# VectorE's later residual updates and take matrices move from the opening of an expert into its first four steps

## The chip, the core and the metric

The kernel runs on one core of a Trainium2 chip. Its engines are TensorE (PE in the rows; PEld is its loading of weights), VectorE (DVE), ScalarE (ACT), GpSimd (POOL) and SyncE (SP, which here only issues copies); the copies run on 16 DMA engines. Each engine works through a program of its own, and they wait for each other at semaphores. The metric is the device time of one execution in microseconds.

## What is computed

A decoder trunk of two layers over 256 tokens of width 1024, in fp32: each layer is a token mixer (three kinds of attention heads) and a channel mixer, each behind an RMS norm and added to the residual. The channel mixer of layer 0 is dense. That of layer 1, where the change lies, picks two of eight experts for each token:

```
def _swiglu(u, w_gate, w_up, w_down):
    hid = silu(u @ w_gate) * (u @ w_up)
    return hid @ w_down

def _moe(u, router_w, w_gate, w_up, w_down):
    logits = u @ router_w
    top_val, top_idx = lax.top_k(logits, 2)
    gates = softmax(top_val)
    combine = sum(one_hot(top_idx, 8) * gates[..., None], axis=-2)
    return sum(combine[..., e:e+1] * _swiglu(u, w_gate[e], w_up[e], w_down[e]) for e in range(8))
```

`w_gate` and `w_up` are 1024 x 2816 for each expert, `w_down` is 2816 x 1024.

## The kernel before

**Splitting.** To keep fp32 accuracy every operand of a product is split in two: ScalarE writes a rounded copy (`w_high`, line 562), VectorE the rest (`w_low`, line 895: `raw` minus `w_high`), and TensorE does three matmuls for each product (lines 1398 to 1400). Weights come in units of 128 x 2048 (1 MB). For each unit SyncE issues the copy into one of nine slots of `raw` when VectorE's split of an earlier unit is done, ScalarE makes `w_high`, VectorE makes `w_low` (below: a split), TensorE uses both. There are three slots for split units, so ScalarE may write unit u+3 when TensorE has used unit u.

**Steps of an expert.** The 2816 hidden columns are done in 11 steps of 256, numbered 0 to 10 here, each with two units of gate and up weights and one of down weights: 33 units for each expert. TensorE's order is: `turn` of step k (it transposes `hidden`, line 1637), the two gate/up units of step k+1, the down unit of step k, `turn` of step k+1, and so on. ScalarE gives `gated` (the silu, line 751) and `hid_high` (line 755). VectorE's order in step k (`step` in `ffn_steps`) is: split of the first gate/up unit of step k+1; the product `hidden` (`mul`, line 1177: `gated` times the up part), for which the turn of step k waits; split of the second gate/up unit; `hid_low` (line 1182); split of the down unit.

**Change of experts.** The tokens of an expert are gathered by matmuls with a 0/1 matrix `take` (`gather`, in the last step but one of the expert before), their results are put back by four pairs of scatter matmuls with `give`, the turned matrix (lines 1749 and 1750), which write banks 4, 1, 3 and 7 of PSUM. VectorE then does four residual updates, `resid_part` 0 to 3 (line 1301): `resid` plus gate times a bank. It also writes the two halves of `take` for the next expert (`make_take`, line 1284), which it may do when TensorE has turned the present ones. The gather of the next expert waits for them.

Step 0 of an expert stands in `opening` (line 1303): `mul`, the splits of the second gate/up unit of step 1 and of the down unit of step 0, update 0 of the expert before, `hid_low`. Behind it, at the end of `expert`, come the updates 1 to 3:

```
                        opening(n + 1, base + FFN_UNITS, lambda: resid_part(e, n, 0))
                    for m in range(1, 4):
                        resid_part(e, n, m)
```

Then the loop over experts jumps back, and `ffn_steps` of the next expert begins with `begun`, which makes the takes, and runs steps 1 to 8 in a loop of four turns with two steps each, then the steps 9 and 10 written out. Expert 0 has an opening without updates ahead of the loop, expert 7 is written out behind it. What stands in a row on one engine runs in that order; nothing reorders it.

Of the kernel before, what the change touches and what calls it, by code (L numbers as in the profile page):

```python
# [19 lines left out]
F32 = mybir.dt.float32  # L20
# [15 lines left out]
def hybrid_trunk(nc, x, mix_norm, w_in, forget_bias, head_norm, w_out, ffn_norm,  # L36
# [35 lines left out]
    with ctx:  # L72
# [819 lines left out]
        def _(dve):  # L892
# [197 lines left out]
            def mix(layer):  # L1090
# [74 lines left out]
                    split_block(times + 2, 2, 0)  # L1165
                split_block(times + 2, 2, 1)

            def ffn_steps(base, first_step, blocks, split0, begun, x_part, following):

                def unit_low(i, number, slot):  # L1170
                    low(slot, number, (split0 + i) % SPLITS)

                def mul(count):
                    dve.wait_ge(activated, count + 1)
                    if not isinstance(count, int) or count:
                        dve.wait_ge(hid_turned, count)
                    dve.tensor_tensor(hidden[:, 0:blocks, :], gated[:, 0:blocks, :], psum[:, 0:blocks, 256:512],  # L1177
                                      ALU.mult).then_inc(hidden_done, 1)

                def hid(count):  # L1180
                    dve.wait_ge(hid_high_done, count + 1)
                    dve.tensor_tensor(hid_low[:, :, 0:blocks * P],  # L1182
                                      bank(2)[:, 0:2 * blocks * P].rearrange("p (c s) -> p c s", c=2),
                                      hid_high[:, :, 0:blocks * P].bitcast(F32), ALU.subtract
                                      ).then_inc(hid_low_done, 1)

                def step(number, count, ring):
                    unit_low(2, number + 3, ring[0])
                    mul(count)
                    unit_low(3, number + 4, ring[1])  # L1190
                    hid(count)
                    unit_low(4, number + 5, ring[2])

                if blocks > 1:
                    mul(first_step)
                    unit_low(3, base + 3, RING_A[1])
                    hid(first_step)
                    unit_low(4, base + 4, RING_A[2])
                begun()
                with dve.Fori(0, PAIRS - 1) as it:  # L1200
                    step(base + it * 6 + 2, first_step + it * 2 + 1, RING_B)
                    step(base + it * 6 + 5, first_step + it * 2 + 2, RING_A)
                step(base + 3 * (STEPS - 2) - 1, first_step + STEPS - 2, RING_B)
                number, count = base + 3 * (STEPS - 1) - 1, first_step + STEPS - 1
                if blocks > 1 or not following:
                    unit_low(2, number + 3, LAST)
                    mul(count)
                    x_part()
                    hid(count)
                    if following:  # L1210
                        following(0)
                else:

                    following(0)
                    mul(count)
                    x_part()
                    unit_low(3, number + 4, LAST)
                    hid(count)
                    following(1)

            def nothing():
                pass

            mix(0)
# [1 line left out]
            dve.wait_ge(router_high_done, 1)  # L1226
            dve.tensor_tensor(small_low[:, :, :], small_raw[:, :, :], small_high[:, :, :].bitcast(F32),
                              ALU.subtract).then_inc(router_low_done, 1)
            ffn_steps(DENSE_BASE, 0, TB, DENSE_BASE % SPLITS, nothing, nothing, lambda i: mix_low(1, i))
            mix(1)  # L1230
            for t in range(TB):
# [44 lines left out]
            def experts(number):  # L1276
                unit0 = MOE_BASE + number * EXPERTS * FFN_UNITS
                split0 = unit0 % SPLITS
                n0 = number * EXPERTS

                def make_take(e):

                    for t in range(TB):
                        dve.tensor_scalar(take[:, t, 0:slots], iota_row[:, 0:slots], rank[:, t, bass.ds(e, 1)],
                                          chosen[:, t, bass.ds(e, 1)], ALU.is_equal, ALU.mult
                                          ).then_inc(take_done, 1)

                def low_x(n):
                    for b, g in enumerate((1, 3)):
                        dve.wait_ge(x_high_done, n * 2 + (b + 1))  # L1290
                        dve.tensor_tensor(act_low[:, 4 * b:4 * b + 4, 0:P],
                                          bank(g).rearrange("p (k s) -> p k s", k=4),
                                          act_high[:, 4 * b:4 * b + 4, 0:P].bitcast(F32), ALU.subtract
                                          ).then_inc(x_low_done, 1)

                def resid_part(e, n, m):

                    half, t, g = SCATTER[m]
                    dve.wait_ge(scattered, n * 4 + (m + 1))
                    r = resid[:, t, half * HALF:(half + 1) * HALF]  # L1300
                    dve.scalar_tensor_tensor(r, bank(g), gate[:, t, bass.ds(e, 1)], r, ALU.mult, ALU.add)  # L1301

                def opening(n, base, between=None):

                    count = STEPS + n * STEPS
                    dve.wait_ge(activated, count + 1)
                    dve.wait_ge(hid_turned, count)
                    dve.tensor_tensor(hidden[:, 0:1, :], gated[:, 0:1, :], psum[:, 0:1, 256:512],
                                      ALU.mult).then_inc(hidden_done, 1)
                    low(RING_A[1], base + 3, (split0 + 3) % SPLITS)  # L1310
                    low(RING_A[2], base + 4, (split0 + 4) % SPLITS)
                    if between:
                        between()
                    dve.wait_ge(hid_high_done, count + 1)
                    dve.tensor_tensor(hid_low[:, :, 0:P], bank(2)[:, 0:2 * P].rearrange("p (c s) -> p c s", c=2),
                                      hid_high[:, :, 0:P].bitcast(F32), ALU.subtract).then_inc(hid_low_done, 1)

                def expert(e, n, base, last):
                    def begun():
                        if not last:  # L1320
                            dve.wait_ge(take_turned, n + 1)
                            make_take(e + 1)

                    def x_part():
                        if not last:
                            low_x(n + 1)

                    def following(i):
                        at = i if i else -1
                        low((*FIRST, RING_A[0])[i], base + (FFN_UNITS + at), (split0 + at) % SPLITS)  # L1330

                    ffn_steps(base, STEPS + n * STEPS, 1, split0, begun, x_part, None if last else following)
                    if not last:
                        following(2)
                    for half in range(2):
                        hs = slice(half * HALF, (half + 1) * HALF)
                        dve.wait_ge(y_high_done, n * 2 + (half + 1))
                        dve.tensor_tensor(y_low[:, hs], bank(4 + half), y_high[:, hs].bitcast(F32), ALU.subtract
                                          ).then_inc(y_low_done, 1)
                    if last:  # L1340
                        resid_part(e, n, 0)
                    else:
                        opening(n + 1, base + FFN_UNITS, lambda: resid_part(e, n, 0))
                    for m in range(1, 4):
                        resid_part(e, n, m)

                if number:

                    chain(dve.tensor_scalar(rank[:, :, :], rank[:, :, :], -float(slots), None, ALU.add))
                    for i, slot in enumerate((*FIRST, RING_A[0])):  # L1350
                        low(slot, unit0 + i, (split0 + i) % SPLITS)
                make_take(0)
                if not number:
                    mix_low(1, MIX_UNITS + 1)
                    mix_low(1, MIX_UNITS + 2)
                low_x(n0)
                opening(n0, unit0)
                with dve.Fori(0, EXPERTS - 1) as e:
                    expert(e, e + n0, unit0 + e * FFN_UNITS, False)
                expert(EXPERTS - 1, n0 + EXPERTS - 1, unit0 + (EXPERTS - 1) * FFN_UNITS, True)  # L1360
# [430 lines left out]
```

## Time and profile before

| | us |
|---|---|
| median of 3 runs | 1319.64 (1319.1 to 1320.58) |
| the profiled execution | 1320.88 |
| its span, first to last instruction | 1319.1 |
| TensorE busy (matmuls) | 1266.5 |
| VectorE busy | 993.1 |
| ScalarE busy | 818.4 |
| weight splits on VectorE, 329 of 2292 ns | 752.6 |
| residual updates behind experts, 32 of 741 ns | 22.3 |
| take matrices, 16 of 338 ns | 4.7 |

The profile is of one execution, from which all durations come; the median is of other runs. Busy times are sums over the span and overlap each other. The matmuls are pipelined, so a busy TensorE is not one at its peak; where TensorE waits is read from its list of waits and from the starts of its matmuls. The experts run from about 522 us to the end. VectorE's operations overlap a little at their ends, so the time from one start to the next (below: a slot) is shorter than the duration printed.

### The profile page before, as it was taken

How to read it: one execution, taken by the hardware profiler on the slowest of the kernel's cores; microseconds unless marked ns; L12 is line 12 of the kernel's file. 1: busy time of each engine (PE TensorE's matmuls, PEld its weight loads, DVE VectorE, ACT ScalarE, POOL GpSimd, SP SyncE). 2: the span in 40 equal slices, each digit the busy share in tenths (PEclk: the TensorE clock that was granted, in tenths of full speed). 3: DMA queues.
4: the chain of work that ended last, by engine and by line, in shares of the span. 5: the costliest groups of instructions: out<-in, count | busy, mean ns of one | idle time of the engine just before them, and what ended most of it. 6: DMA issues, size and time to landing. Idle time of an engine off the chain costs nothing.

```text
span 1319.1 us, 18639 instructions
## 1 busy us (share of the span) xinstructions
PE 1266.5 (96%) x6328; PEld 1062.3 (81%) x6328; DVE 993.1 (75%) x952; ACT 818.4 (62%) x815; POOL 55.9 (4%) x98
## 2 busy tenths in 40 slices
PE   8998999999899889999999999999999999999996
PEld 7997778888689877888788788788788788788785
DVE  5757554444555666988988988988998988988986
ACT  4475444444346544777777777777777777777774
POOL 5100100000200100000000000000000000000000
PEclk9999999999899988999999999999999999999999
DMA  9842155557453243999999999999999999998991
GB/s 323 260 125 92 64 192 191 184 182 247 135 189 100 96 144 96 368 350 329 363 357 325 364 360 321 361 366 317 364 366 315 360 366 311 361 366 282 350 366 47
DMA packets 265867, 351.37 MB, mean 266 GB/s; under 512 B 11748, under 2 KB 230884, under 8 KB 265828
## 3 DMA queue, kind: packets, MB, share of 16 engines
q1 hardware_dynamic: 264820, 347.19, 78.4%
q0 software_dynamic: 1008, 3.67, 0.9%
q8 instruction: 24, 0.39, 0.1%
q14 instruction: 15, 0.12, 0.0%
HBM read 349.77 MB, written 1.05 MB: 266 GB/s over the span
## 4 chain that ended last, share of the span: by engine, by line
PE 86%; DVE 8%; issue 2%; ACT 2%; DMA 0%; POOL 0%; DVEq 0%; POOLq 0%; ACTq 0%
PE psum L1398 26%; PE psum L1400 26%; PE psum L1399 25%; DVE w_low L895 3%; PE psum L1637 2%; DVE resid L1301 1%; PE psum L1528 1%; PE psum L1425 1%; PE psum L1381 1%; PE psum L1717 1%; PE psum L1718 1%; PE psum L1727 1%; DVE rows L906 0%; DMA gain<-in_mix_norm 0%; PE psum L1463 0%
## 5 line engine op out<-in xcount | busy, mean ns | idle before, releaser
L895 DVE TENSOR_TENSOR w_low<-raw,w_high 128x2048 fp32r<-128x2048 f32 x329 | 752.6, 2292 | 174.1 <-ACT w_high L562 173.7
L562 ACT ACTIVATE w_high<-raw 128x2048 fp32r<-128x2048 f32 x329 | 628.9, 1914 | 129.2 <-PE psum L1400 128.8
L1398 PE MATMUL psum<-w_high,act_high 128*128 128x512 f32 x1008 | 406.1, 403 | 4.8 <-DVE act_low L913 3.3
L1400 PE MATMUL psum<-w_high,act_low 128*128 128x512 f32 x1008 | 396.1, 393 | 0.0
L1399 PE MATMUL psum<-w_low,act_high 128*128 128x512 f32 x1008 | 395.7, 393 | 0.0
L1398 PEld LDWEIGHTS psum<-w_high,act_high 128*128 128x128 f32 x1008 | 191.0, 190 | 44.0 <-DVE act_low L913 3.8
L1400 PEld LDWEIGHTS psum<-w_high,act_low 128*128 128x128 f32 x1008 | 190.8, 189 | 41.4
L1399 PEld LDWEIGHTS psum<-w_low,act_high 128*128 128x128 f32 x1008 | 191.4, 190 | 36.8
L1398 PE MATMUL psum<-w_high,hid_high 128*128 128x512 f32 x440 | 172.6, 392 | 2.5 <-DVE hid_low L1182 2.5
L1400 PE MATMUL psum<-w_high,hid_low 128*128 128x512 f32 x440 | 171.7, 390 | 0.0
L1399 PE MATMUL psum<-w_low,hid_high 128*128 128x512 f32 x440 | 171.3, 389 | 0.0
L755 ACT ACTIVATE hid_high<-psum 128x256 fp32r<-128x256 f32 (+1 forms) x99 | 40.4, 408 | 111.3 <-PE psum L1637 110.8
L751 ACT ACTIVATE gated<-psum 128x256 f32<-128x256 f32 (+1 forms) x99 | 40.5, 409 | 106.0 <-PE psum L1400 106.0
L1398 PEld LDWEIGHTS psum<-w_high,hid_high 128*128 128x128 f32 x440 | 82.6, 188 | 19.6 <-issue 2.9
L1400 PEld LDWEIGHTS psum<-w_high,hid_low 128*128 128x128 f32 x440 | 82.6, 188 | 17.2
L1399 PEld LDWEIGHTS psum<-w_low,hid_high 128*128 128x128 f32 x440 | 82.6, 188 | 16.6
L1398 PE MATMUL psum<-act_high,w_high 128*128 128x256 f32 x256 | 73.9, 289 | 0.0
L1400 PE MATMUL psum<-act_high,w_low 128*128 128x256 f32 x256 | 72.4, 283 | 0.0
L1399 PE MATMUL psum<-act_low,w_high 128*128 128x256 f32 x256 | 72.4, 283 | 0.0
L1182 DVE TENSOR_TENSOR hid_low<-psum,hid_high 128x256 fp32r<-128x256 f32 (+1 forms) x91 | 41.0, 451 | 28.2 <-ACT hid_high L755 28.2
L1177 DVE TENSOR_TENSOR hidden<-gated,psum 128x256 f32<-128x256 f32 (+1 forms) x91 | 40.6, 446 | 21.4 <-ACT gated L751 21.4
L1637 PE MATMUL psum<-ident,hidden 128*128 128x128 f32 x220 | 40.6, 274 | 10.7 <-DVE hidden L1177 9.7
(211 smaller groups left out, 932.0 us busy)
## 6 DMA issues: line engine op xcount, KB each, us to landing
raw<-in_moe_w_gate SPq DMA_DIRECT2D x176, 512.0 KB, 5.6
raw<-in_moe_w_up SPq DMA_DIRECT2D x176, 512.0 KB, 7.3
raw<-in_moe_w_down SPq DMA_DIRECT2D x88, 1024.0 KB, 7.4
raw<-in_w_in SPq DMA_DIRECT2D x24, 1024.0 KB, 9.0
raw<-in_dense_w_gate SPq DMA_DIRECT2D x22, 512.0 KB, 4.0
raw<-in_dense_w_up SPq DMA_DIRECT2D x22, 512.0 KB, 4.9
raw<-in_dense_w_down SPq DMA_DIRECT2D x11, 1024.0 KB, 4.9
raw<-in_w_out SPq DMA_DIRECT2D x8, 1024.0 KB, 5.6
```

What stands on the lines that cost most here:

```text
L562: act.activation(w_high[:, split, :], raw[:, slot, :], ACT.Copy).then_inc(high_done, 1)
L751: act.activation(gated[:, 0:blocks, :], psum[:, 0:blocks, 0:256], ACT.Silu).then_inc(activated, 1)
L755: act.activation(hid_high[:, :, 0:blocks * P], bank(2)[:, 0:2 * blocks * P] .rearrange("p (c s) -> p c s", c=2), ACT.Copy).then_inc(hid_hi ...
L895: dve.tensor_tensor(w_low[:, split, :], raw[:, slot, :], w_high[:, split, :].bitcast(F32), ALU.subtract).then_inc(low_done, 1)
L1177: dve.tensor_tensor(hidden[:, 0:blocks, :], gated[:, 0:blocks, :], psum[:, 0:blocks, 256:512], ALU.mult).then_inc(hidden_done, 1)
L1182: dve.tensor_tensor(hid_low[:, :, 0:blocks * P], bank(2)[:, 0:2 * blocks * P].rearrange("p (c s) -> p c s", c=2), hid_high[:, :, 0:blocks ...
L1301: dve.scalar_tensor_tensor(r, bank(g), gate[:, t, bass.ds(e, 1)], r, ALU.mult, ALU.add)
L1381: ins = pe.transpose(bank(first_bank + 2 * t + j)[:, k * P:(k + 1) * P], rows[:, t, (4 * j + k) * P:(4 * j + k + 1) * P], ident[:, :])
L1398: pe.matmul(dst, lhs_high, rhs_high, start=first, stop=False)
L1399: pe.matmul(dst, lhs_high, rhs_low, start=False, stop=False)
L1400: return pe.matmul(dst, lhs_low, rhs_high, start=False, stop=last)
L1637: ins = pe.transpose(bank(2)[:, d0:d0 + P], hidden[:, t, c * P:(c + 1) * P], ident[:, :])
```

## The change

The helpers `mul`, `hid` and `step` move out of `ffn_steps`, and `step` can call a function behind its last split. `opening` now holds steps 0 to 4 of an expert, written out, and calls `spares(m)`: update 0 stands where it stood, update 1 behind the last split of step 1, update 2 behind that of step 2, update 3 behind that of step 3. The inner loop keeps two turns (steps 5 to 8) in the experts; the jump back of the expert loop and the takes behind it now come after step 4. The dense layer runs the same instructions in the same order, and the last expert keeps its four updates in a row. No instruction is added or removed in what is executed, but for the loops' own.

```
+            def opening(base, first_step, blocks, split0, spares):
...
+                mul(blocks, first_step)
+                unit_low(3, base + 3, RING_A[1])
...
+                unit_low(4, base + 4, RING_A[2])
+                spares(0)
+                hid(blocks, first_step)
+                for it in range(2):
+                    step(base + it * 6 + 2, first_step + it * 2 + 1, RING_B, blocks, split0, lambda: spares(2 * it + 1))
+                    step(base + it * 6 + 5, first_step + it * 2 + 2, RING_A, blocks, split0, lambda: spares(2 * it + 2))
...
+            def step(number, count, ring, blocks, split0, spare=None):
+                low(ring[0], number + 3, (split0 + 2) % SPLITS)
+                mul(blocks, count)
+                low(ring[1], number + 4, (split0 + 3) % SPLITS)
+                hid(blocks, count)
+                low(ring[2], number + 5, (split0 + 4) % SPLITS)
+                if spare:
+                    spare()
...
                 begun()
-                with dve.Fori(0, PAIRS - 1) as it:
...
+                with dve.Fori(0 if blocks > 1 else 2, PAIRS - 1) as it:
...
                     if last:
-                        resid_part(e, n, 0)
+                        for m in range(4):
+                            resid_part(e, n, m)
                     else:
-                        opening(n + 1, base + FFN_UNITS, lambda: resid_part(e, n, 0))
-                    for m in range(1, 4):
-                        resid_part(e, n, m)
+                        opening(base + FFN_UNITS, STEPS + (n + 1) * STEPS, 1, split0,
+                                lambda m: resid_part(e, n, m) if m < 4 else None)
```

The order of VectorE's program shows it at two places (`ISA` and `REGISTER_ALU` are register work of its sequencer). The first is the end of the opening at a change of experts, from update 0 on. Before:

```order
L1301 SCALAR_TENSOR_TENSOR resid<-psum,gate,resid 128x512
L1315 TENSOR_TENSOR hid_low<-psum,hid_high 128x2x128
L1299 REGISTER_ALU
L1301 ISA
L1301 SCALAR_TENSOR_TENSOR resid<-psum,gate,resid 128x512
L1299 REGISTER_ALU
L1301 SCALAR_TENSOR_TENSOR resid<-psum,gate,resid 128x512
L1299 REGISTER_ALU
L1301 SCALAR_TENSOR_TENSOR resid<-psum,gate,resid 128x512
L1358 REGISTER_ALU
L1358 COMPARE_AND_BRANCH
```

After, from the same update (now line 1317) on VectorE:

```order
L1317 SCALAR_TENSOR_TENSOR resid<-psum,gate,resid 128x512
L1195 TENSOR_TENSOR hid_low<-psum,hid_high 128x2x128
L894 REGISTER_ALU
L895 TENSOR_TENSOR w_low<-raw,w_high 128x2048
L1187 REGISTER_ALU
L1190 TENSOR_TENSOR hidden<-gated,psum 128x256
```

Behind `hid_low` of step 0 the first split of step 1 and the product `hidden` follow at once; the three updates and the jump back have left this place.

The second place is the passage from step 1 to step 2 on VectorE, from the split of the down unit on. Before:

```order
L895 TENSOR_TENSOR w_low<-raw,w_high 128x2048
L894 REGISTER_ALU
L895 TENSOR_TENSOR w_low<-raw,w_high 128x2048
L1174 REGISTER_ALU
L1177 TENSOR_TENSOR hidden<-gated,psum 128x256
```

After, on the same engine and in the same place:

```order
L895 TENSOR_TENSOR w_low<-raw,w_high 128x2048
L1315 REGISTER_ALU
L1317 ISA
L1317 SCALAR_TENSOR_TENSOR resid<-psum,gate,resid 128x512
L894 REGISTER_ALU
L895 TENSOR_TENSOR w_low<-raw,w_high 128x2048
L1187 REGISTER_ALU
L1190 TENSOR_TENSOR hidden<-gated,psum 128x256
```

An update stands between the down split of a step and the first split of the next; steps 2 to 3 and 3 to 4 read the same. Behind step 4 the takes stand in this place, after the jump back. From the loop's first row to its jump the body of VectorE's expert loop has 77 rows of the program before and 113 after; TensorE's has 236 in both.

## Rows read from the trace of the kernel before

**Rows 1.** The page: busy time by engine, and the chain that ended last.

```profile
PE 1266.5 (96%) x6328; PEld 1062.3 (81%) x6328; DVE 993.1 (75%) x952; ACT 818.4 (62%) x815; POOL 55.9 (4%) x98
...
PE 86%; DVE 8%; issue 2%; ACT 2%; DMA 0%; POOL 0%; DVEq 0%; POOLq 0%; ACTq 0%
```

**Rows 2.** TensorE's waits, 620 to 1216: us in total, times, longest.

```profile
PE psum L1637 <- DVE hidden L1177: 7.6, 6, 1.3
```

**Rows 3.** VectorE in order of time, into expert 3: start, us, instruction [idle before].

```profile
822.59 0.74 DVE L1301 SCALAR_TENSOR_TENSOR resid<-psum,gate,resid 128x512 f32<-128x512 f32 x1
823.25 0.41 DVE L1315 TENSOR_TENSOR hid_low<-psum,hid_high 128x256 fp32r<-128x256 f32 x1
823.59 2.06 DVE L1301 SCALAR_TENSOR_TENSOR resid<-psum,gate,resid 128x512 f32<-128x512 f32 x3
825.56 0.59 DVE L1284 TENSOR_SCALAR take<-iota_row,rank,chosen 128x128 fp32r<-128x128 f32 x2
826.08 2.28 DVE L895 TENSOR_TENSOR w_low<-raw,w_high 128x2048 fp32r<-128x2048 f32 x1
828.28 0.41 DVE L1177 TENSOR_TENSOR hidden<-gated,psum 128x256 f32<-128x256 f32 x1
```

**Rows 4.** TensorE in order of time there, around the turn of step 1.

```profile
827.08 0.39 PE L1400 MATMUL psum<-w_high,hid_low 128*128 128x512 f32 x1
828.74 0.44 PE L1637 MATMUL psum<-ident,hidden 128*128 128x128 f32 x2 [1.27 <-DVE hidden L1177]
829.03 0.49 PE L1398 MATMUL psum<-w_high,act_high 128*128 128x512 f32 x1
```

**Rows 5.** TensorE in order of time, expert 0, around the turn of step 1.

```profile
530.46 0.39 PE L1400 MATMUL psum<-w_high,hid_low 128*128 128x512 f32 x1
530.70 0.38 PE L1637 MATMUL psum<-ident,hidden 128*128 128x128 f32 x2
530.83 0.48 PE L1398 MATMUL psum<-w_high,act_high 128*128 128x512 f32 x1
```

**Rows 6.** TensorE in order of time, expert 7, around the turn of step 1.

```profile
1224.74 0.39 PE L1400 MATMUL psum<-w_high,hid_low 128*128 128x512 f32 x1
1225.80 0.44 PE L1637 MATMUL psum<-ident,hidden 128*128 128x128 f32 x2 [0.67 <-DVE hidden L1177]
1225.99 0.49 PE L1398 MATMUL psum<-w_high,act_high 128*128 128x512 f32 x1
```

**Rows 7.** ScalarE in order of time, into expert 3: first unit of step 2, and `gated`.

```profile
822.07 1.92 ACT L562 ACTIVATE w_high<-raw 128x2048 fp32r<-128x2048 f32 x1 [1.99 <-PE psum L1400]
824.92 0.39 ACT L751 ACTIVATE gated<-psum 128x256 f32<-128x256 f32 x1 [0.93 <-PE psum L1400]
```

**Rows 8.** VectorE in order of time, expert 3, from the down split of step 2.

```profile
839.97 2.29 DVE L895 TENSOR_TENSOR w_low<-raw,w_high 128x2048 fp32r<-128x2048 f32 x1 [0.32 <-ACT w_high L562]
842.47 2.29 DVE L895 TENSOR_TENSOR w_low<-raw,w_high 128x2048 fp32r<-128x2048 f32 x1 [0.21 <-ACT w_high L562]
844.68 0.41 DVE L1177 TENSOR_TENSOR hidden<-gated,psum 128x256 f32<-128x256 f32 x1
845.59 2.29 DVE L895 TENSOR_TENSOR w_low<-raw,w_high 128x2048 fp32r<-128x2048 f32 x1 [0.50 <-ACT w_high L562]
```

**Rows 9.** TensorE's weight loads of two turns that follow each other, expert 3.

```profile
837.10 0.37 PEld L1637 LDWEIGHTS psum<-ident,hidden 128*128 128x128 f32 x2
...
845.53 0.37 PEld L1637 LDWEIGHTS psum<-ident,hidden 128*128 128x128 f32 x2
```

**Rows 10.** A window of a steady step: us, busy by engine, clock, DMA share, GB/s.

```profile
837.30:845.70 8.40, 8.40 (x39) 6.93 (x38) 7.37 (x6) 6.30 (x5) 0.00 (x0) 1.00 1.07 367
```

**Rows 11.** All queues, 720 to 1200 (MB, share); copies of down units (us to landing).

```profile
q1 hardware_dynamic: 126929, 167.11, 102.6%
...
raw<-in_moe_w_down SPq DMA_DIRECT2D x53, 1024.0 KB, 7.7
```

**Rows 12.** SyncE's waits for gate/up units, 620 to 1216.

```profile
SPq L370 <- DVE w_low L895: 283.2, 125, 5.1
```

More of the change, by code:

```diff
@@ L1166, in mix, with unit_low, mul, hid @@
                 split_block(times + 2, 2, 1)
+            def opening(base, first_step, blocks, split0, spares):
+                def unit_low(i, number, slot):
+                    low(slot, number, (split0 + i) % SPLITS)
+                mul(blocks, first_step)
+                unit_low(3, base + 3, RING_A[1])
+                if blocks > 1:
+                    hid(blocks, first_step)
+                    unit_low(4, base + 4, RING_A[2])
+                    return
+                unit_low(4, base + 4, RING_A[2])
+                spares(0)
+                hid(blocks, first_step)
+                for it in range(2):
+                    step(base + it * 6 + 2, first_step + it * 2 + 1, RING_B, blocks, split0, lambda: spares(2 * it + 1))
+                    step(base + it * 6 + 5, first_step + it * 2 + 2, RING_A, blocks, split0, lambda: spares(2 * it + 2))
+            def mul(blocks, count):
+                dve.wait_ge(activated, count + 1)
+                if not isinstance(count, int) or count:
+                    dve.wait_ge(hid_turned, count)
+                dve.tensor_tensor(hidden[:, 0:blocks, :], gated[:, 0:blocks, :], psum[:, 0:blocks, 256:512],
+                                  ALU.mult).then_inc(hidden_done, 1)
+            def hid(blocks, count):
+                dve.wait_ge(hid_high_done, count + 1)
+                dve.tensor_tensor(hid_low[:, :, 0:blocks * P],
+                                  bank(2)[:, 0:2 * blocks * P].rearrange("p (c s) -> p c s", c=2),
+                                  hid_high[:, :, 0:blocks * P].bitcast(F32), ALU.subtract
+                                  ).then_inc(hid_low_done, 1)
+            def step(number, count, ring, blocks, split0, spare=None):
[6 more added lines that the diff above has]
+                    spare()
             def ffn_steps(base, first_step, blocks, split0, begun, x_part, following):
@@ L1171, in unit_low @@
                     low(slot, number, (split0 + i) % SPLITS)
[L1173 to L1198, printed above, removed]
                 begun()
-                with dve.Fori(0, PAIRS - 1) as it:
-                    step(base + it * 6 + 2, first_step + it * 2 + 1, RING_B)
-                    step(base + it * 6 + 5, first_step + it * 2 + 2, RING_A)
-                step(base + 3 * (STEPS - 2) - 1, first_step + STEPS - 2, RING_B)
+                with dve.Fori(0 if blocks > 1 else 2, PAIRS - 1) as it:
+                    step(base + it * 6 + 2, first_step + it * 2 + 1, RING_B, blocks, split0)
+                    step(base + it * 6 + 5, first_step + it * 2 + 2, RING_A, blocks, split0)
+                step(base + 3 * (STEPS - 2) - 1, first_step + STEPS - 2, RING_B, blocks, split0)
                 number, count = base + 3 * (STEPS - 1) - 1, first_step + STEPS - 1
@@ L1206, in ffn_steps @@
                     unit_low(2, number + 3, LAST)
-                    mul(count)
+                    mul(blocks, count)
                     x_part()
-                    hid(count)
+                    hid(blocks, count)
                     if following:
@@ L1214, in ffn_steps, with nothing @@
                     following(0)
-                    mul(count)
+                    mul(blocks, count)
                     x_part()
                     unit_low(3, number + 4, LAST)
-                    hid(count)
+                    hid(blocks, count)
                     following(1)
-            def nothing():
+            def nothing(*_):
                 pass
@@ L1228, in _ @@
                               ALU.subtract).then_inc(router_low_done, 1)
+            opening(DENSE_BASE, 0, TB, DENSE_BASE % SPLITS, nothing)
             ffn_steps(DENSE_BASE, 0, TB, DENSE_BASE % SPLITS, nothing, nothing, lambda i: mix_low(1, i))
@@ L1301, in resid_part @@
                     dve.scalar_tensor_tensor(r, bank(g), gate[:, t, bass.ds(e, 1)], r, ALU.mult, ALU.add)
[L1303 to L1316, printed above, removed]
                 def expert(e, n, base, last):
@@ L1356, in experts @@
                 low_x(n0)
-                opening(n0, unit0)
+                opening(unit0, STEPS + n0 * STEPS, 1, split0, nothing)
                 with dve.Fori(0, EXPERTS - 1) as e:
```

## The prediction

> **What bounds the kernel now.** I read the page first. TensorE is busy for 96% of the span and VectorE for 75%, and the chain that ended last is 86% TensorE and 8% VectorE [rows 1]. The reader is to see that TensorE is the bound on the whole, so only a place where TensorE stands still can give time. The second view is TensorE's list of waits inside the six full expert periods: one wait fills nearly all of it, the turn of `hidden` behind VectorE's product `hidden`, 7.6 us, six times, 1.3 us the longest [rows 2]. It comes once per expert, so it belongs to the change of experts and not to the steady steps.
>
> The third view is the order of time at one change of experts. VectorE does one residual update behind the two weight splits of the opening, then `hid_low`, then the three other updates, the two take matrices, the first split of step 1 and only then the product `hidden` of step 1 [rows 3]. TensorE starts its last matmul of the down unit at 827.08, turns at 828.74 and starts the next gate/up matmul at 829.03 [rows 4]. The opening of expert 0 has the takes in the same place but no updates, and there the same three starts are 530.46, 530.70 and 530.83 [rows 5]: no wait. So 1.95 us against 0.37 us: **1.58 us** are lost at such a change. Into expert 7 (updates, but no takes behind them) the starts are 1224.74, 1225.80 and 1225.99 [rows 6], 1.25 us, so **0.88 us** are lost. Expert 0 says what TensorE does when the updates are out of the way; it is nearly the changed kernel.
>
> **What is removed.** Behind `hid_low` of step 0 the change leaves neither updates nor takes. The slots that go are 825.56 - 823.59 = 1.97 us for three updates and 826.08 - 825.56 = 0.52 us for two takes [rows 3]. Not all of it is gained, since ScalarE's half of the same unit (`w_high`) sets a floor: it starts at 822.07 and takes 1.92 us [rows 7], so the first split of step 1 can start at about 823.99 + 0.04 = 824.03, where before it started at 826.08. The split's slot is 828.28 - 826.08 = 2.20 us, so the product starts at 826.23 and ends 0.41 us later at 826.64 (ScalarE's `gated`, from 824.92 for 0.39 us, is ready [rows 7]). TensorE's slot for the turn, 0.24 us behind its last down matmul as in expert 0, is 827.32, and the weight load of a turn starts 0.23 us ahead of it, at 827.09. The product is ready 0.4 us before that, counting the hand-over from its end at 828.69 to the turn at 828.74, 0.05 us. The whole wait should go: six changes of experts by 1.58 us and one by 0.88 us are 9.48 + 0.88 = **10.36 us**, all of it on the path, since TensorE is what the end hangs on.
>
> **What is moved in.** Three updates now stand behind the down unit's split of steps 1, 2 and 3, and the takes behind that of step 4. In a steady step of before (8.43 us long, from weight load to weight load of the turn, 837.10 to 845.53 [rows 9]) that split starts at 839.97; VectorE then has an idle 0.21 us, because the next split waits for ScalarE until 842.47; the product follows at 844.68 for 0.41 us, and the split behind it waits again until 845.59 [rows 8]. TensorE's weight load for that turn starts at 845.53 [rows 9]. With an update the row reads: 839.97 + 2.20 (split) + 0.66 (update, 823.25 - 822.59 [rows 3]) = 842.83 for the next split, 0.36 us later than before; product from 845.04 to 845.45; with 0.05 us of hand-over 845.50. The deadline is 845.53. **The cover is there, with 0.03 us to spare**, and what comes next is not moved: the product's slot ends at about 845.38, and the split behind it could not start before 845.59 anyway. The takes need 0.52 us in place of 0.66 us and have 0.17 us to spare. I cost all of this at nothing. It cannot be a gain by itself (nothing that TensorE waits for is made earlier in these steps); the other end is that the whole delay of the split comes through, 0.36 us for each of 21 updates and 0.22 us for each of 7 pairs of takes, 7.6 + 1.5 = 9.1 us. I stay at the lower end because every start in the sum is a row, and allow 0.1 us per update, 2.1 us, in the range, since 0.03 us is as fine as the rows are printed.
>
> What is queued behind these instructions: on VectorE the next split and product, counted above. The updates wait for scatter matmuls that ended a step before, and the takes for a turn of `take` in the expert before, so the waits are met. TensorE's readers of the takes stand in the last step but one, four steps later. TensorE does not write the banks of the three updates before that either. SyncE issues a unit's copy when the split six units earlier has ended. Six units are two steps, 16.86 us; less one split (2.29) and ScalarE's part ahead of it (1.92 + 0.04), the data must be there 12.6 us after issue, and the slowest kind lands in 7.7 us [rows 11]. A split that is 0.36 us later, or 2 us earlier in step 1, stays inside that. Gpsimd has nothing in the experts. The dense part and the last expert's four updates run as before.
>
> **The sum.** The profiled execution took 1320.88 us (span 1319.1 and 1.8 around it); 1320.88 - 10.36 = 1310.5. It lies 1.24 us above the median of the runs, 1319.64, so on the median's footing 1319.64 - 10.36 = **1309.3 us**, 0.8% faster. About 0.2%, 2.6 us, is what a measurement of this kernel can tell from no change.
>
> **Rivals.**
> First, *the new wait in steps 2 to 5*: the slack at the product is not there, and TensorE pays the whole 9.1 us back. For it speaks that the slack is only 0.03 us; against it, that TensorE would have to react to the first hundredths. It gives 1309.3 + 9.1 = 1318.4 us, no change. A chance of 6%.
>
> Second, *the weights' transfers become the bound* once TensorE stops waiting. In a steady step they run at 367 GB/s [rows 10], over 480 us at 167.11 MB / 480 us = 348 GB/s [rows 11], and a pause at each change of experts lets them catch up. If the pause is what keeps them in time, the gain is lost: 1319.6 us. Against it: an expert's 34.6 MB (3 x 1024 x 2816 x 4 bytes) need 94.3 us at 367 GB/s, less than the 97.8 us that the forecast leaves of an expert's 99.4 ((1224.74 - 827.08) / 4 [rows 4, 6]), and SyncE waits 125 times for VectorE, 283.2 us of 596 [rows 12]. 3%.
>
> Third, the **slower** side: *VectorE fetches code at the loop's end*. The body of its expert loop grows from 77 rows of the program to 113. In 480 us of before the queues moved only the copies, no instructions [rows 11], so all loops ran from what was held. If the longer body is not held, each of the six jumps back waits for a fetch. The jump stands behind the down split of step 4, and VectorE can cover about one split, 2.2 us. No row has the price; the nearest is a copy's landing under this load, 7.7 us [rows 11], the other end is nothing, so VectorE stands still for 0 to 5.5 us; the middle is 2.75 us, and with 0.2 us of slack TensorE loses 2.5 us, six times 15 us: 1324 us. It is slower than before from 10.36 / 6 = 1.7 us a jump. For it: a body that is half as long again and lies elsewhere in the program. Against it: TensorE's far longer body of 236 rows is looped over without any fetch. 5%.
> The Trainium skill states in Runtime: NRT & Kernel Launch, section Instruction fetch mechanics, that a small instruction memory is refilled in pages of 256 instructions, two of them held, and that a taken branch to a target outside the held window stalls for a fetch. By that rule 113 rows fit and the sum stays, unless reading ahead has already pushed out the page with the loop's head; that is this rival.
>
> That the change doesn't do what it says is no rival: the order of VectorE's instructions shows the moves.
>
> **How the numbers follow.** The forecast, with up to 2.1 us of it given back, has 86%: 1309.3 us, from 1308.6 (the runs scatter by 0.7 us below their median) to 1311.9. The range need not reach the rivals; I let it run to 1313 for updates that cost a little over 0.1 us, and down to 1307.8 for small losses behind the wait that go with it. Faster by over 0.2%: the forecast and a part of the third rival, 87%. Within 0.2%: the first two rivals, 9%. Slower: the rest of the third, 4%.
>
> **What would show it.** Right: TensorE's waits for `hidden` inside the experts are gone, the turn of step 1 stands 0.24 us behind the last down matmul in all experts, an expert takes 97.8 us, and in steps 2 to 4 the first split starts 0.36 us later than in later steps, with no idle before it. Wrong: waits of some tenths of us for `hidden` in steps 2 to 4 (first rival), ScalarE waiting for weights (second), an instruction queue among the transfers or an idle VectorE ahead of the takes (third).

## The result and the profile after

The changed kernel takes 1314.65 us (median of 6 runs, 1312.24 to 1316.11) against 1319.62 us before (6 runs too): the ratio is 0.9961, with a 95% interval of 0.995 to 0.9972. It is 5.0 us faster where 10.4 were forecast, and outside the forecast range. The profiled execution took 1313.81 us, its span is 1312.1.

The page of the changed kernel, busy time and the chain that ended last (rows 1 before):

```profile
PE 1268.5 (97%) x6328; PEld 1066.4 (81%) x6328; DVE 991.8 (76%) x952; ACT 818.6 (62%) x815; POOL 56.3 (4%) x98
...
PE 92%; DVE 4%; ACT 2%; issue 1%; DMA 0%; POOL 0%; POOLq 0%; DVEq 0%; ACTq 0%
```

VectorE's share of the chain has halved. TensorE's waits of the changed kernel, 515 to 1310 us (us in total, times, longest), against [rows 2]:

```profile
PE psum L1399 <- DVE act_low L1307: 1.3, 7, 0.2
PE psum L1399 <- DVE hid_low L1195: 1.0, 1, 1.0
PE psum L1638 <- DVE hidden L1190: 1.0, 1, 1.0
```

The wait for `hidden` is left once, in the first turn of expert 0, ahead of which nothing was changed. The six of [rows 2] are gone. VectorE of the changed kernel in order of time into expert 3, from update 0 on, which answers to [rows 3]:

```profile
818.93 0.74 DVE L1317 SCALAR_TENSOR_TENSOR resid<-psum,gate,resid 128x512 f32<-128x512 f32 x1
819.59 0.41 DVE L1195 TENSOR_TENSOR hid_low<-psum,hid_high 128x256 fp32r<-128x256 f32 x1
820.36 2.29 DVE L895 TENSOR_TENSOR w_low<-raw,w_high 128x2048 fp32r<-128x2048 f32 x1 [0.35 <-ACT w_high L562]
822.57 0.41 DVE L1190 TENSOR_TENSOR hidden<-gated,psum 128x256 f32<-128x256 f32 x1
```

The split of step 1 now waits for ScalarE, as reckoned, and the product follows at once. TensorE there, around the turn of step 1, which answers to [rows 4]:

```profile
823.42 0.39 PE L1401 MATMUL psum<-w_high,hid_low 128*128 128x512 f32 x1
823.65 0.38 PE L1638 MATMUL psum<-ident,hidden 128*128 128x128 f32 x2
823.78 0.47 PE L1399 MATMUL psum<-w_high,act_high 128*128 128x512 f32 x1
```

From the last down matmul to the next gate/up matmul are 0.36 us, where there were 1.95: the change does what it was made for at this place. Two other places give time back.

**Behind an update.** VectorE of the changed kernel from update 1 on, one step later:

```profile
828.50 0.74 DVE L1317 SCALAR_TENSOR_TENSOR resid<-psum,gate,resid 128x512 f32<-128x512 f32 x1
829.16 2.28 DVE L895 TENSOR_TENSOR w_low<-raw,w_high 128x2048 fp32r<-128x2048 f32 x1
831.36 0.41 DVE L1190 TENSOR_TENSOR hidden<-gated,psum 128x256 f32<-128x256 f32 x1
```

The product ends at 831.77. TensorE's weight loads and matmuls around the turn that waits for it (two views, PEld and PE):

```profile
831.85 0.38 PEld L1638 LDWEIGHTS psum<-ident,hidden 128*128 128x128 f32 x2
832.35 0.19 PEld L1399 LDWEIGHTS psum<-w_high,act_high 128*128 128x128 f32 x1
...
832.08 0.38 PE L1638 MATMUL psum<-ident,hidden 128*128 128x128 f32 x2
832.36 0.49 PE L1399 MATMUL psum<-w_high,act_high 128*128 128x512 f32 x1
```

The turn starts in its slot, 8.43 us behind the one before, and no wait is printed. But the gate/up matmul behind it starts 0.28 us after the turn, not 0.13 as at 823.78: where `hidden` has only just come, the turn is on time and what stands behind it is late. This step takes 8.59 us. Behind update 3 the same happens, and there the list of weight loads prints the delay, though not as a wait for `hidden`:

```profile
849.38 0.19 PEld L1399 LDWEIGHTS psum<-w_high,act_high 128*128 128x128 f32 x1 [0.16 <-issue]
```

**At the end.** VectorE of the changed kernel in order of time, the last four updates and the memset that releases the final norm:

```profile
1298.25 2.73 DVE L1317 SCALAR_TENSOR_TENSOR resid<-psum,gate,resid 128x512 f32<-128x512 f32 x4 [0.26 <-PE psum L1751]
1303.48 0.06 DVE L1368 MEMSET most<- 128x1 f32 x1 [2.51 <-issue]
```

Before, the same two lines:

```profile
1307.62 2.72 DVE L1301 SCALAR_TENSOR_TENSOR resid<-psum,gate,resid 128x512 f32<-128x512 f32 x4 [0.26 <-PE psum L1750]
1310.57 0.06 DVE L1367 MEMSET most<- 128x1 f32 x1 [0.23 <-issue]
```

VectorE idles 2.51 us in place of 0.23, for nothing that another engine does. Between the two instructions lie only the load of a condition and the branch over the second round of experts, which these inputs never need. The changed order is written out there a second time, so the jump skips 52 rows of the program more than before, and its target stands 106 rows further down.

### The profile page after: what moved, and what is told of

It is laid out like the page before. It is cut to its first block, busy times and chain, and to the rows that moved or that the text cites. A ratio compares the mean times of both kernels' runs of the same rounds, so it can differ in the third digit from the quotient of the medians.

```text
span 1312.1 us, 18591 instructions
## 1 busy us (share of the span) xinstructions
PE 1268.5 (97%) x6328; PEld 1066.4 (81%) x6328; DVE 991.8 (76%) x952; ACT 818.6 (62%) x815; POOL 56.3 (4%) x98
## 4 chain that ended last, share of the span: by engine, by line
PE 92%; DVE 4%; ACT 2%; issue 1%; DMA 0%; POOL 0%; POOLq 0%; DVEq 0%; ACTq 0%
PE psum L1399 27%; PE psum L1401 27%; PE psum L1400 27%; PE psum L1638 2%; PE psum L1529 1%; PE psum L1426 1%; DVE w_low L895 1%; PE psum L1382 1%; PE psum L1718 1%; PE psum L1719 1%; PE psum L1728 1%; PE psum L1751 1%; PE psum L1750 1%; DVE rows L906 0%; DMA gain<-in_mix_norm 0%
## 5 line engine op out<-in xcount | busy, mean ns | idle before, releaser
L1190 DVE TENSOR_TENSOR hidden<-gated,psum 128x256 f32<-128x256 f32 (+1 forms) x99 | 44.0, 444 | 31.7 <-ACT gated L751 31.7
L1195 DVE TENSOR_TENSOR hid_low<-psum,hid_high 128x256 fp32r<-128x256 f32 (+1 forms) x99 | 44.3, 448 | 28.2 <-ACT hid_high L755 28.2
L468 POOL TENSOR_SCALAR ssq<-ssq 128x1 f32<-128x1 f32 x10 | 5.5, 553 | 1036.3 <-ACT rows L576 1036.3
```

Of the source, the lines that this page charges most:

```text
L1195: dve.tensor_tensor(hid_low[:, :, 0:blocks * P], bank(2)[:, 0:2 * blocks * P].rearrange("p (c s) -> p c s", c=2), hid_high[:, :, 0:blocks ...
```

## The experiments

Theory A: the forecast gain is there, and two losses are taken from it, the product that comes late behind an update, and a jump at the end whose target must be fetched first. Theory B: the missing 5 us belong to something common to all runs, the part ahead of the experts, the transfers, or scatter. To keep the scatter out, each profile is cut in three: the experts, from the first turn of expert 0 to the last down unit's first matmul, VectorE's idle time ahead of the memset, and the rest. What is left behind the experts, without that idle time, is 15.84 to 15.94 us in all ten profiles. All times in us; the first line is the first profile of before. Each ratio is to runs of the kernel before that were taken along with that kernel, whose medians lie between 1319.18 and 1320.53, so it is not the quotient of two medians of this table.

| kernel | experts: from, to, length | idle at the end | median | ratio to before (95%) |
|---|---|---|---|---|
| before | 522.22 to 1303.03: 780.81 | 0.23 | 1319.62 | |
| changed | 521.02 to 1293.66: 772.64 | 2.51 | 1314.65 | 0.9961 (0.995 to 0.9972) |
| after_again | 521.05 to 1293.79: 772.74 | 2.60 | 1314.62 | 0.9965 (0.9953 to 0.9977) |
| takes_only | 522.55 to 1300.40: 777.85 | 2.55 | 1318.64 | 0.9993 (0.9984 to 1.0002) |
| behind_product | 520.53 to 1290.95: 770.42 | 2.76 | 1312.53 | 0.9949 (0.9936 to 0.9963) |
| no_second_round | 520.65 to 1293.30: 772.65 | none | 1312.99 | 0.9947 (0.9934 to 0.9961) |
| both_no_round | 520.41 to 1290.86: 770.45 | none | 1310.38 | 0.993 (0.9916 to 0.9944) |
| short_round | 522.65 to 1293.12: 770.47 | 0.24 | 1310.70 | 0.9929 (0.9916 to 0.9943) |
| long_jump | 521.55 to 1302.35: 780.80 | 2.52 | 1322.40 | 1.002 (1.0011 to 1.0029) |
| mid_jump | 522.27 to 1303.06: 780.79 | 0.24 | 1319.86 | 0.9994 (0.9984 to 1.0004) |

**after_again**, the changed kernel as it is.

> The changed kernel once more, to see what repeats from run to run. Theory A (two named losses): an expert takes 98.15 us again, with steps of about 8.6 us twice behind each change of experts, and VectorE idles about 2.5 us ahead of its memset of `most` at the end; time 1313.5 to 1315.5. Theory B (the missing 5 us are scatter of the part ahead of the experts and of the transfers): the long steps or the idle time at the end are not there in this profile, and the time lies anywhere from 1309 to 1316.

Both losses repeat to 0.1 us. What does not repeat over the ten profiles is the start of the experts, 520.41 to 522.65, in a part that all of these kernels run alike: a single profile can be 1 us off to either side for that alone. The part of theory B that blamed scatter for the loss falls.

**behind_product** moves the three updates by two lines:

```
                 mul(blocks, count)
+                if spare:
+                    spare()
                 low(ring[1], number + 4, (split0 + 3) % SPLITS)
                 hid(blocks, count)
                 low(ring[2], number + 5, (split0 + 4) % SPLITS)
-                if spare:
-                    spare()
```

> The changed kernel, with the updates 1 to 3 behind the product `hidden` of steps 1 to 3 in place of behind the down unit's split. Theory A (the product of the step behind an update comes some hundredths too late for the turn): every step takes 8.43 us, an expert about 97.85 us in place of 98.15, 2.3 us less in all, about 1312.3; the idle 2.5 us at the end stay. Theory B (steps of 8.6 us come from elsewhere, for instance from the transfers): an expert stays at 98.15 us, 1314.6.

The experts become another 2.2 us shorter, 770.42 us, and the median goes to 1312.53. VectorE of this kernel in order of time, into expert 3, around the product of step 2:

```profile
829.84 0.41 DVE L1190 TENSOR_TENSOR hidden<-gated,psum 128x256 f32<-128x256 f32 x1
830.17 0.74 DVE L1317 SCALAR_TENSOR_TENSOR resid<-psum,gate,resid 128x512 f32<-128x512 f32 x1
830.83 2.28 DVE L895 TENSOR_TENSOR w_low<-raw,w_high 128x2048 fp32r<-128x2048 f32 x1
```

And TensorE of this kernel there:

```profile
830.92 0.38 PE L1638 MATMUL psum<-ident,hidden 128*128 128x128 f32 x2
831.06 0.48 PE L1399 MATMUL psum<-w_high,act_high 128*128 128x512 f32 x1
```

The product ends at 830.25, 0.44 us ahead of its weight load (830.69), and the gate/up matmul follows the turn by 0.14 us. The update now takes the idle 0.50 us ahead of the second split [rows 8], and that split has nothing on TensorE that waits for it at once. An expert takes 97.84 us. So the long steps were the product's, not the transfers'. Nor is it the update itself that holds up TensorE: in the changed kernel update 2 stands in the same place as updates 1 and 3, but its product ends 0.24 us ahead of the weight load, and its step loses nothing.

**takes_only** puts the updates back into the opening and leaves the takes where the change put them:

```
                 hid(blocks, first_step)
+                for m in range(1, 4):
+                    spares(m)
                 for it in range(2):
-                    step(..., lambda: spares(2 * it + 1))
-                    step(..., lambda: spares(2 * it + 2))
+                    step(...)
+                    step(...)
```

> The changed kernel, with the updates 1 to 3 back behind `hid_low` of step 0, so that only the takes move (behind step 4) and the program has the changed kernel's length. Theory A: each of six changes of experts loses 0.88 us in place of 1.58 (as into expert 7 before), 4.2 us less; no step of 8.6 us; the idle 2.5 us at the end stay, 2.3 us more: about 1317.7. Theory B (no loss at the end that goes with the program's length): about 1315.4.

TensorE's waits in this kernel, 600 to 1200 us:

```profile
PE psum L1640 <- DVE hidden L1192: 4.5, 6, 0.8
```

The wait is back six times, 0.8 us each in place of 1.3. The experts are 2.96 us shorter than before, 0.49 for each of six changes of experts, which is the 0.52 us slot of the takes [rows 3] and not the 0.70 expected. The expectation had read it off expert 7, which differs in two more things: update 0 started 3.63 us behind the turn there and not 3.71 as in the others, and the gate/up matmul came 0.19 us behind the turn that had waited [rows 6], not 0.29 [rows 4]. The median is 1 us below that of the runs of before beside it, which the interval does not tell from no change: the takes alone bring 3.0, and the jump at the end takes 2.3 back.

**no_second_round** leaves out VectorE's branch for tokens that overflow an expert's 128 places (never taken here):

```
-            with dve.If(dve.value_load(spill[0:1, 0:1], min_val=0, max_val=1) > 0):
-                experts(1)
             dve.memset(most[:, :], 0.0).then_inc(moe_done, 1)
```

> The changed kernel, with VectorE's branch for a second round of experts (never taken with these inputs) left out, so that VectorE has no jump over that code at the end. Theory A (the jump waits for a fetch of instructions): the idle time ahead of the memset of `most` goes from 2.5 to 0.3 us or less, 2.3 us less in all, about 1312.3. Theory B (the idle time is something else, for instance the load of the condition or the scatter of that run): idle time and time as in the changed kernel, 1314.6.

The idle time is gone, the experts are as in the changed kernel, and the median is 1.7 us lower than the changed kernel's, with the profiled run 2.9 us lower. So the loss sits in the branch; it could still be the load of its condition.

**long_jump** decides that from the other side. It is the kernel before, with instructions that are never executed:

```
             with dve.If(dve.value_load(spill[0:1, 0:1], min_val=0, max_val=1) > 0):
                 experts(1)
+                for _ in range(106):
+                    dve.memset(most[:, :], 0.0)
```

> The kernel before, with 106 more instructions at the end of VectorE's never-taken second round, so that the jump at the end skips 224 rows of its program in place of 118; what is executed is the same. Theory A (a jump to code that is not held waits for a fetch): idle ahead of the memset of `most` 2.3 to 2.8 us in place of 0.23, one instruction packet more, 2.4 us slower than before: about 1322. Theory B (the loss at the end comes from something in the changed order of the experts): as before, 1319.7, idle 0.23 us.

VectorE of this kernel at the end, and the page's count of instruction packets on the queue that changes:

```profile
1312.22 0.06 DVE L1369 MEMSET most<- 128x1 f32 x1 [2.52 <-issue]
...
q14 instruction: 16, 0.13, 0.0%
```

Nothing that is executed differs, the load of the condition is the same, the experts take 780.80 us as before, and the idle time is 2.52 us with one packet more than the 15 of the profile before. The kernel is 0.2% slower than before. The transfers show when the additional packet moves. This is the instruction queue in that idle time, first of this kernel (1309.8 to 1312.2), then of the changed kernel (1300.98 to 1303.48):

```profile
q14 instruction: 1, 0.01, 1.3%
...
q14 instruction: 1, 0.01, 0.9%
```

In the idle 0.23 us of the kernel before (1310.34 to 1310.57) there is no packet. So VectorE stands still while instructions are fetched; the packet itself is under way for only 0.4 to 0.5 us (an estimate from its share of 16 engines' time in these windows), and what the rest of the 2.3 us goes into the profile does not show. The jump's length, or the place of its target, is the cause: both are 106 rows more than before.

**short_round** has the updates behind the product and, for the second round alone, the short opening of before, so that the jump is as long as before again and its target only 53 rows further down; everything is computed.

```
+            def opening(base, first_step, blocks, split0, spares, written_out=True):
...
+                if not written_out:
+                    for m in range(1, 4):
+                        spares(m)
+                    return
...
-                with dve.Fori(0 if blocks > 1 else 2, PAIRS - 1) as it:
+                with dve.Fori(first_pair, PAIRS - 1) as it:
```

> Updates behind the product, and VectorE's never-taken second round of experts written in the short form of before (opening with step 0 alone), so that the jump over it at the end skips 118 rows of the program, as before, in place of 170; all of the computation is there. Theory A1 (the length of the jump decides whether the target is held): idle ahead of the memset of `most` 0.2 to 0.3 us, experts as with the updates behind the product (770.4 us from the first turn of expert 0 to the last down unit), time about 1310.2. Theory A2 (the place in the program decides, which is the changed kernel's): idle 2.5 us or more, time about 1312.5.

VectorE of this kernel at the end, and the page's instruction packets:

```profile
1300.69 0.06 DVE L1373 MEMSET most<- 128x1 f32 x1 [0.24 <-issue]
...
q14 instruction: 15, 0.12, 0.0%
```

Idle time and packets are those of before. This kernel beats both the kernel before and the changed one: 1310.70 us, 0.9929 of before (0.9916 to 0.9943). Against the changed kernel it has a shorter jump and another place of the target, and so leaves open which of them counts; its theories A1 (length) and A2 (place) did not allow for that.

**mid_jump** separates the two: it is long_jump with 52 idle instructions in place of 106. Its jump is as long as the changed kernel's, its target where short_round has it.

> The kernel before, with 52 more instructions at the end of VectorE's never-taken second round: the jump at the end skips 170 rows, as long as in the changed kernel, and its target stands at row 672, where that of short_round stood (673), not at 725 as in the changed kernel and long_jump. If the length of the jump decides: idle ahead of the memset 2.3 to 2.8 us, 16 packets, about 2.4 us slower than before. If the place of the target decides: idle 0.23 us, 15 packets, no change.

VectorE of this kernel at the end, and the page's instruction packets:

```profile
1310.61 0.06 DVE L1369 MEMSET most<- 128x1 f32 x1 [0.24 <-issue]
...
q14 instruction: 15, 0.12, 0.0%
```

No wait, no packet more, no change of time. So the length does not decide but the place: jumps of 118 and 170 rows to a target 53 and 52 rows further down than before cost nothing, jumps of 170 and 224 rows to one 106 rows further down cost 2.3 us.

**both_no_round** is behind_product with the branch of no_second_round left out.

> Updates behind the product, and VectorE's branch for a second round left out altogether: both named losses are gone. If there are only these two, experts take 770.4 us, idle at the end is 0, and the time is 1319.7 - 10.4 + 0.1 = 1309.4, with 0.2 us less for the load of the condition: 1309.2 to 1310.2. If a third loss is hidden in the spread of the runs, it stays above 1311.

1310.38 us is 0.2 us above the expected stretch and 0.3 us below short_round. In the profile the two named losses are all: the experts take what they take in behind_product, VectorE does not idle ahead of the memset, and the rest behind the experts is as in the other kernels.

## Why the prediction was wrong, step by step

**The wait that is removed: right.** 10.36 us was the sum. With the updates out of the product's way the experts go from 780.81 to 770.42 us, 10.39 us less, and an expert takes 97.84 us, as foreseen. Expert 0 [rows 5], read as a trial run that the old trace already held, gave this term.

**"I cost all of this at nothing": too low by 2.2 us, the first step that failed.** In the changed kernel the experts are 8.17 us shorter, not 10.39. The arithmetic of the starts was right to 0.01 us (8.43 us of step, a split 0.66 us behind the update, a product that ends 0.08 us ahead of the weight load). The deadline was wrong: I took the start of the turn's weight load as the time by which `hidden` is wanted. Coming 0.08 us ahead of it left the turn in its slot and cost 0.15 us at the matmul behind. That late matmul then gives the next product more room: in step 3 of expert 3 it ends at 840.20, 0.24 us ahead of its weight load at 840.44, and nothing is lost. So the first and the third update pay and the second does not. Experts 1 to 6 take 98.15 to 98.19 us where they take 97.84 in behind_product, 0.3 us more each, and in expert 7 0.2 us are lost: 2.2 us in all. It is the first rival at a quarter of its price, and 0.1 us over the 2.1 us that the range allowed for it. The price of a product that has only just come stood in the prediction's own rows: behind a turn that had waited for `hidden`, the gate/up matmul follows after 0.29 us [rows 4] or, in expert 7, 0.19 us [rows 6], and not after 0.13 us [rows 5]. The changed kernel has 0.28 to 0.31 us in experts 1 to 6 and 0.20 to 0.21 us in expert 7. The takes did cost nothing: behind the turn that follows them (857.69 in expert 3) the next turn comes at 866.11, 8.42 us later.

**The end of the program: 2.3 us that the sum did not hold, the second step that failed.** "The dense part and the last expert's four updates run as before" was true of the instructions, not of the jump behind them. The third rival had the mechanism, and I priced it at the one jump that I looked at, the loop's, where it cost nothing: the takes behind the jump back start 853.92 - 851.71 = 2.21 us after the split ahead of them, without a gap, and between 720 and 1190 us no instruction packet moves. A change that writes code out must be followed to every place where that code stands, here a copy that never runs.

The Trainium skill, in Runtime: NRT & Kernel Launch, section Instruction fetch mechanics, says that a taken branch out of the held window stalls for a fetch of the target's page. The runs agree that it is the place of the target that counts, with a packet that moves inside the idle time, and put 2.3 us on it. The same section speaks of pages of 16 KB; on the queue that gets the extra packet the packets are 0.13 MB / 16 = 8 KB, and there the measurement decides.

**The sum, put right.** 10.39 - 2.22 - 2.28 = 5.9 us; measured are 5.0, with an interval of 3.7 to 6.6. The 0.9 us between them lie inside the interval and are less than the start of the experts moves from profile to profile. But they have the same sign elsewhere: all six kernels with the three updates moved gain 0.6 to 1.9 us less by their medians than their profiles' experts and idle time give (both_no_round 8.8 of 10.6, short_round 8.5 of 10.3). Behind the start of the experts the profiles leave no room for it, and ahead of it these kernels run the same instructions; where it comes from stays open.

**The other rivals.** The transfers did not become the bound: ScalarE waits for TensorE alone in the experts, and with the updates behind the product an expert takes the 97.84 us that the forecast without any new limit gave. The slower side did not come, but long_jump shows its price: without the gain, the fetch alone makes the kernel 0.2% slower.

**The range.** It allowed one of the losses, and both came. With 0.03 us of slack in the sum, a part loss at that place should have been a case of its own beside the others, and not the edge of the forecast. Two of its figures do not follow from the rows: the three runs of the table reach 0.54 us below their median, not 0.7, and 1309.3 + 2.1 is 1311.4, not 1311.9. With both put right the result still lies outside.

## What to carry to other kernels

Work that is moved into idle time should go where the instruction behind it has slack of its own: here behind the product that TensorE waits for, not ahead of it. A producer that was ready just as its consumer's slot came was already late here, so treat a tenth of a microsecond of slack as none, and look at how a consumer that has had to wait goes on: the rows of before showed that price. Where code is written out, look at where the targets of the jumps behind it come to stand, and keep the copies that rarely run short.

## What the runs showed of the hardware that was not expected

A turn whose operand came 0.06 to 0.09 us ahead of its weight load started on time, but the matmul behind it came 0.15 to 0.18 us late in experts 1 to 6 and 0.07 to 0.08 us late in expert 7, and no wait for `hidden` is printed. 0.14 us ahead, which comes once, in expert 7, cost 0.02 us; 0.21 and 0.44 us ahead cost nothing that shows (behind_product). What makes expert 7 differ was not tried. A taken jump on VectorE cost 2.3 us, with one more instruction packet that moves while VectorE is idle, when its target stood 106 rows further down in the program than before, and nothing at 52 and 53 rows; a jump of 170 rows came both with and without the cost. Where between 53 and 106 rows the edge lies was not tried. A loop of 113 rows jumped back without any cost that shows.
